# Separate rings for the down and up rows, a second test for left-out rows, and weight transfers of 2 MB

**Profiler page.** How to read it: one execution, slowest core, us unless ns; L and a number is a source line. 1 busy time by engine, 2 the same in 40 slices (tenths; PEclk the granted TensorE clock), 3 DMA queues, 4 the chain that set the end, 5 groups by cost and what they waited for, 6 DMA issues and landing times.

```text
span 931.7 us, 5793 instructions; the slowest of 8 cores (913.6 to 931.7 us)
## 1 busy us (share of the span) xinstructions
PE 579.9 (62%) x2352; PEld 181.5 (19%) x2352; DVE 216.5 (23%) x362; ACT 47.2 (5%) x95; POOL 201.2 (22%) x133
## 2 busy tenths in 40 slices
PE   4766778977666666655666677656543436445547
PEld 1211233423111111111112122111111112111112
DVE  1000010200000100001000106632555454654462
ACT  0200010110000000000000111000000000000000
POOL 0000000000000000000000000123886676785570
PEclk9999999999999999998999999967777777777777
DMA  9999999999999999999999999996999899999992
GB/s 286 339 338 342 332 340 337 343 342 338 339 342 334 345 342 336 339 342 344 336 342 337 340 339 336 343 332 231 294 334 345 309 317 317 340 340 328 315 319 97
DMA packets 47563, 302.51 MB, mean 325 GB/s; under 512 B 10214, under 2 KB 10470, under 8 KB 10842
## 3 DMA queue, kind: packets, MB, share of 16 engines
q1 hardware_dynamic: 28960, 207.64, 65.6%
q0 software_dynamic: 18576, 94.50, 29.9%
HBM read 341.32 MB, written 0.52 MB: 367 GB/s over the span
## 4 chain that ended last, share of the span: by engine, by line
DMA 84%; PE 10%; issue 3%; POOL 2%; SPq 1%; DVE 0%; another core or an unknown queue 0%; ACT 0%; POOLq 0%; DVEq 0%
DMA slot<-stream 63%; DMA slot<-up,expert 16%; PE bank L603 5%; DMA slot<-down,expert 5%; PE bank L417 3%; PE bank L342 2%; POOL slot L324 2%; SPq L284 1%; DVE x L995 0%; DVE gate L994 0%; ACT L742 0%; ACT gate L739 0%; DVE diag L970 0%; SPq L288 0%
## 5 line engine op out<-in xcount | busy, mean ns | idle before, releaser
L342 PE MATMUL bank<-slot,cond_rep 128*64 128x512 f32 x768 | 203.1, 655 | 122.0 <-DMA slot<-stream 121.8
L324 POOL DMA_INDIRECT slot<-down,expert x64 | 90.2, 1409 | 667.7 <-PE bank L342 618.3
L603 PE MATMUL bank<-slot,diag 128*64 128x512 f32 x512 | 145.2, 727 | 136.6 <-DMA slot<-up,expert 133.7
L342 PE MATMUL bank<-slot,h_t 128*64 128x512 f32 x448 | 106.5, 602 | 45.8 <-DMA slot<-stream 44.7
L324 POOL DMA_INDIRECT slot<-up,expert x63 | 106.4, 1689 | 40.6 <-issue 18.0
L983 DVE CUSTOM_DVE_ANT_0 products_a<-slot,h_rows 128x2048 f32<-128x2048 f32 x32 | 73.4, 2293 | 130.1 <-DMA slot<-down,expert 130.0
L342 PEld LDWEIGHTS bank<-slot,cond_rep 128*64 128x64 f32 x768 | 50.5, 145 | 268.0 <-DMA slot<-stream 185.3
L603 PEld LDWEIGHTS bank<-slot,diag 128*64 128x64 f32 x512 | 45.8, 167 | 236.1 <-issue 217.1
L983 DVE CUSTOM_DVE_ANT_0 products_b<-slot,h_rows 128x2048 f32<-128x2048 f32 x32 | 73.2, 2288 | 8.0 <-DMA slot<-down,expert 7.8
L342 PEld LDWEIGHTS bank<-slot,h_t 128*64 128x64 f32 x448 | 28.7, 136 | 118.2 <-DMA slot<-stream 66.8
L342 PE MATMUL bank<-slot,m_t 128*64 128x512 f32 x128 | 31.0, 605 | 19.1 <-DMA slot<-stream 18.4
(11 more groups left out here) (153 smaller groups left out, 196.7 us busy)
## 6 DMA issues: line engine op xcount, KB each, us to landing
slot<-stream SPq DMA_DIRECT2D x194, 1024.0 KB, 33.9
xr<-x_rows SPq DMA_DIRECT2D x1, 1024.0 KB, 13.3
pool_wt<-pool_w SPq DMA_DIRECT2D x1, 1024.0 KB, 32.0
keys<-keys_t SPq DMA_DIRECT2D x1, 1024.0 KB, 35.7
slot<-down,expert POOLq DMA_INDIRECT x64, 21.7
slot<-up,expert POOLq DMA_INDIRECT x63, 21.0
vec<-vec_in SPq DMA_DIRECT2D x1, 488.5 KB, 3.3
out<-x SPq DMA_DIRECT2D x1, 256.0 KB, 2.2
```

Of the source, the lines that this page charges most:

```text
L324: pool.indirect_dma_start(slot[q % RING][:, :], None, down if kind == "down" else up, bass.IndirectOffsetOnAxis(ap=expert[:, column(n):col ...
L342: mm = pe.matmul(bank[b][h * T:(h + 1) * T, :], lhs(cc), w[:, c, h, :], start=(cc == 0 and not opened), stop=(cc == 2 * count - 1))
L603: mm = pe.matmul(bank[g][h * T:(h + 1) * T, :], diag[n // PER % DIAGS][:, n % PER, :], rows[:, h * BANK:(h + 1) * BANK], start=(n == 0), s ...
```

**Old kernel.**

| what | value |
|---|---|
| median of 3 runs | 933.52 us (932.42 to 934.5) |
| the profiled execution's own time | 933.49 us |
| its span, slowest core | 931.7 us |
| spans of the 8 cores | 913.6 to 931.7 us |
| busy: TensorE matmul / VectorE / GpSimd / ScalarE | 579.9 / 216.5 / 201.2 / 47.2 us |
| moved by DMA | 302.51 MB, mean 325 GB/s |

**Reference program.**

```python
def peer_ffn(h, w_query, sub_keys, expert_down, expert_up):
    q = (hf @ w_query).reshape(n_tok, PEER_HEADS, 2, PEER_HALF)
    s = jnp.einsum('nhpd,hpkd->nhpk', q, sub_keys)
    sv, si = lax.top_k(s, PEER_TOPK)
    ...
    top, pos = lax.top_k(cand, PEER_TOPK)
    idx = jnp.take_along_axis(cidx, pos, axis=-1)
    gate = jax.nn.softmax(top, axis=-1)
    ...
        u = expert_down[ib]
        a = jnp.einsum('td,thkd->thk', hb, u)
        act = (jax.nn.gelu(a, approximate=False) * gb)
        vv = expert_up[ib]
        return jnp.einsum('thk,thkd->td', act, vv)

# setup_inputs scales what it drew:
    factors = {'b_ada': 8.0, 'norm1_g': 6.721, 'q_norm_g': 8.0, 'k_norm_g': 8.0, 'attn_sinks': 8.0,
               'pool_scale': 3.853, 'norm2_g': 8.0, 'w_query': 3.842, 'sub_keys': 3.865,
               'expert_down': 4.283, 'expert_up': 3.845}
    # norm2_g is 1 + 0.05 * normal, expert_down is D ** -0.5 * normal, before the factor
```

**Modification.** Four things change. The weight stream goes in 97 transfers of 2 MB into six pairs of slots. The down rows get a ring of 11 places (seven buffers that earlier stages have left, and four slots of the stream) and the up rows a ring of 8 slots; the first three groups of down rows are issued ahead of the first up rows, and each later group three ahead. `h2_rows` is written by TensorE into four PSUM banks, after the second round of sub-scores, and VectorE reads it there. The row numbers of the up rows are made after the GELU of their group: a row whose product of GELU and softmax weight is zero is left out. ScalarE now writes the diagonals.

```diff
+LEAD = 3
+GATHERS = [("down", n) for n in range(PER * LEAD)]
 for _g in range(PICK_GROUPS):
     GATHERS += [("up", PER * _g + n) for n in range(PER)]
-GATHERS[-1:] = [("up_half", 0), ("up_half", 1)]
+    if _g + LEAD < PICK_GROUPS:
+        GATHERS += [("down", PER * (_g + LEAD) + n) for n in range(PER)]
+LEFT = [n % RING for n in range(N_TILES - RING, N_TILES)]
+HOMES = 7
+DOWN_RING, UP_RING = HOMES + 4, RING - 4
...
+        homes = [home_xr, home_mod, home_xn2, home_last, home_h2t, home_keys, home_query]
+        down_row = homes + [slot[s] for s in LEFT[:4]]
+        up_row = [slot[s] for s in LEFT[4:]]
...
+        h2_rows = ctx.enter_context(nc.psum_tensor("h2_rows", [P, 4 * BANK], F32))
...
-                    for n in range(a, b):
+                    for n in range(a, b, 2):
                         if n >= RING:
-                            sp.wait_ge(tile_used, n - RING + 1)
-                        sp.dma_start(slot[n % RING][:, :], stream[n]).then_inc(tile_landed[n % RING], 16)
+                            sp.wait_ge(tile_used, n - RING + 2)
+                        sp.dma_start(slot_pair[n % RING // 2][:, :], stream[n // 2])\
+                          .then_inc(pair_landed[n % RING // 2], 16)
...
+                for kind, n in GATHERS:
+                    if kind == "down":
+                        s = n % DOWN_RING
+                        if n % (PICKS // 2) == 0:
+                            pool.wait_ge(experts_ready, n // (PICKS // 2) + 1)
+                        if n >= DOWN_RING:
+                            pool.wait_ge(dots_done, n - DOWN_RING + 1)
+                        elif n >= HOMES:
+                            pool.wait_ge(tile_used, N_TILES - RING + n - HOMES + 1)
+                        elif homes[n] is home_mod:
+                            pool.wait_ge(cols_done, 4)
+                        elif homes[n] is home_h2t:
+                            pool.wait_ge(h2r_done, 1)
+                        elif homes[n] is home_keys:
+                            pool.wait_ge(sub_done, 2)
...
                     else:
+                        s = n % UP_RING
+                        if n % PER == 0:
+                            pool.wait_ge(ups_chosen, n // PER + 1)
+                        if n >= UP_RING:
+                            pool.wait_ge(ups_done, n - UP_RING + 1)
+                        else:
+                            pool.wait_ge(tile_used, N_TILES - UP_RING + n + 1)
...
+                pe.wait_ge(sub_copied, 2)
+                for cc in range(C):
+                    mm = pe.transpose(h2_rows[:, cc * P:(cc + 1) * P], h2_t[:, cc, :], ident)
+                mm.then_inc(h2r_done, 1)
+                product("gate2_0", 2, cond_lhs, t0=5, opened=True)
...
+                    act.wait_ge(acts_ready, k + 1)
+                    if k >= DIAGS:
+                        act.wait_ge(ups_done, PER * (k - DIAGS + 1))
+                    for n in range(PER):
+                        act.activation(diag[k % DIAGS][:, n, :], v("token"), ACT.Identity,
+                                       scale=acts[:, PER * k + n:PER * k + n + 1]).then_inc(diag_ready, 1)
...
                     dve.wait_ge(gelu_done, k + 1)
-                    step(dve.tensor_tensor(acts[:, cols], gelus[:, cols], weights[:, picks_of(k)], ALU.mult))
...
+                    dve.tensor_tensor(acts[:, cols], gelus[:, cols], weights[:, picks_of(k)], ALU.mult)\
+                       .then_inc(acts_ready, 1)
+                    dve.wait_ge(acts_ready, k + 1)
+                    step(dve.tensor_scalar(no_up[:, :], acts[:, cols], 0.0, float(N_EXPERTS), ALU.is_equal, ALU.mult))
+                    step(dve.tensor_tensor(up_f[:, :], expert_all[:, picks_of(k)], no_up[:, :], ALU.add))
+                    dve.tensor_copy(up_rows[:, cols], up_f[:, :]).then_inc(ups_chosen, 1)
...
-                    if n % PER == 0 and n:
-                        weighted(n // PER - 1)
-                weighted(PICK_GROUPS - 1)
+                    if n % PER == PER - 1:
+                        weighted(n // PER)
```

More of the change, by code:

```diff
@@ L80, in column @@
     return n // TOPK * TOPK + n // PER % 4 + n % PER * 4
-GATHERS = [("down", n) for n in range(PER)]
+LEAD = 3
+GATHERS = [("down", n) for n in range(PER * LEAD)]
 for _g in range(PICK_GROUPS):
-    if _g + 1 < PICK_GROUPS:
-        GATHERS += [("down", PER * (_g + 1) + n) for n in range(PER)]
     GATHERS += [("up", PER * _g + n) for n in range(PER)]
-GATHERS[-1:] = [("up_half", 0), ("up_half", 1)]
+    if _g + LEAD < PICK_GROUPS:
[3 more added lines that the diff above has]
+DOWN_RING, UP_RING = HOMES + 4, RING - 4
 FINAL = [(0, 0, BANK), (1, 0, BANK // 2), (1, BANK // 2, BANK)]
-PLACE = {what: N_TILES + n for n, what in enumerate(GATHERS)}
 VEC = [("c", C), ("b_shift1", C), ("b_scale1", C), ("b_shift2", C), ("b_scale2", C), ("g1", C), ("g2", C),
@@ L126, in build @@
         cond_rep = at("cond_rep", [P, C, T], o + 6 * KB + 512)
+        home_mod = at("home_mod", [P, D], o + 10 * KB + 512)
         mod_row = [at(f"mod_row{k}", [P, 2, BANK], o + (10 + 4 * k) * KB + 512) for k in range(2)]
@@ L137, in build @@
         sq2 = at("sq2", [P, HALF], o + 20 * KB)
-        products_a = at("products_a", [P, D], o + 16 * KB)
+        home_xn2 = at("home_xn2", [P, D], o + 16 * KB)
+        home_h2t = at("home_h2t", [P, D], o)
+        home_keys = at("home_keys", [P, D], o + 24 * KB)
         keys = at("keys", [P, 2 * PH, NK], o + 24 * KB)
@@ L159, in build @@
         k_t = at("k_t", [P, NKV, P], o + 50 * KB + 512)
-        h2_rows = at("h2_rows", [P, D], o)
+        home_xr = at("home_xr", [P, D], o)
+        home_query = at("home_query", [P, D], o + 8 * KB)
         q_rows = [at(f"q_rows{b}", [P, BANK], o + (8 + 2 * b) * KB) for b in range(2)]
@@ L176, in build @@
         key_ij = at("key_ij", [P, 2, 2, TOPK], o + 35 * KB + 512)
-        expert_f = at("expert_f", [P, 2, TOPK], o + 35 * KB + 768)
+        expert_f = at("expert_f", [P, 4, TOPK], o + 41 * KB)
         no_row = at("no_row", [P, 2, TOPK], o + 37 * KB + 640)
+        down_f = at("down_f", [P, 2, TOPK], o + 35 * KB + 768)
+        up_rows = at("up_rows", [P, PICKS], o + 41 * KB + 256, U32)
+        no_up = at("no_up", [P, PER], o + 41 * KB + 512)
+        up_f = at("up_f", [P, PER], o + 41 * KB + 576)
         expert = at("expert", [P, PICKS], o + 36 * KB, U32)
-        half_f = at("half_f", [P, 2], o + 37 * KB + 512)
-        half_row = at("half_row", [P, 2], o + 37 * KB + 544, U32)
         top = at("top", [P, 4, TOPK], o + 36 * KB + 256)
@@ L186, in build @@
         acts = at("acts", [P, PICKS], o + 37 * KB + 256)
-        products = [products_a, at("products_b", [P, D], o + 42 * KB)]
+        products = [at("products_a", [P, D], o + 16 * KB), at("products_b", [P, D], o + 24 * KB)]
+        home_last = at("home_last", [P, D], o + 42 * KB)
         DIAGS = 3
@@ L190, in build @@
         o += 51 * KB + 512
-        slot = [at(f"slot{s}", [P, TILE], o + 8 * KB * s) for s in range(RING)]
+        slot_pair = [at(f"slot_pair{s}", [P, 2 * TILE], o + 16 * KB * s) for s in range(RING // 2)]
+        slot = [slot_pair[s // 2][:, s % 2 * TILE:(s % 2 + 1) * TILE] for s in range(RING)]
+        homes = [home_xr, home_mod, home_xn2, home_last, home_h2t, home_keys, home_query]
+        down_row = homes + [slot[s] for s in LEFT[:4]]
+        up_row = [slot[s] for s in LEFT[4:]]
         def v(name):
@@ L213, in build @@
         w_sum, w_inv = vector(4), vector(4)
-        bank = [ctx.enter_context(nc.psum_tensor(f"bank{b}", [P, BANK], F32)) for b in range(8)]
+        low_banks = [ctx.enter_context(nc.psum_tensor(f"bank{b}", [P, BANK], F32)) for b in range(4)]
+        h2_rows = ctx.enter_context(nc.psum_tensor("h2_rows", [P, 4 * BANK], F32))
+        bank = [*low_banks, *(h2_rows[:, b * BANK:(b + 1) * BANK] for b in range(4))]
         def blocks(b, n):
@@ L226, in build @@
         x_taken, x1_loaded = sem("x_taken"), sem("x1_loaded")
-        tile_landed = [sem(f"tile_landed{s}") for s in range(RING)]
+        pair_landed = [sem(f"pair_landed{s}") for s in range(RING // 2)]
         tile_used = sem("tile_used")
@@ L256, in build @@
         h2_even, h2_odd = sem("h2_even"), sem("h2_odd")
-        h2r_done, h2r_copied = sem("h2r_done"), sem("h2r_copied")
+        h2r_done = sem("h2r_done")
         qr_copied, qrt_done, qrt_copied = sem("qr_copied"), sem("qrt_done"), sem("qrt_copied")
@@ L260, in build @@
         experts_ready, top_ready, top_exp = sem("experts_ready"), sem("top_ready"), sem("top_exp")
-        row_landed = [sem(f"row_landed{s}") for s in range(RING)]
+        down_landed = [sem(f"down_landed{s}") for s in range(DOWN_RING)]
+        up_landed = [sem(f"up_landed{s}") for s in range(UP_RING)]
+        acts_ready = sem("acts_ready")
         dots_done, gelu_done, diag_ready, ups_done = (sem("dots_done"), sem("gelu_done"), sem("diag_ready"),
                                                       sem("ups_done"))
```

(76 more changed lines are left out.)

**Predicted.** The kernel was taken to be bound by what its DMA engines move; 933.5 - 62 (bytes) + 3 (later start) + 5 (unevenness), less rounding and a little from earlier first gathers, was given as 873 us, range 852 to 893.

**After the run.** Run time went down by 6.4%.

The kernel after takes 876.67 us (median of 10 runs, 874.42 to 884.57) against 936.77 us for the kernel before in the same sessions. The ratio is 0.9358, 95% interval 0.933 to 0.9387: some 60 us less. The forecast was 873 us.

A forecast was written before the change was run, and what follows sets the result against it.

The forecast's parts named there:

- 44% of the fetched up rows meet a GELU of zero: 20.8 MB, 62 us: Up-row gathers: 44% of about 47 MB left out, 20.8 MB; at 335 GB/s that is 62 us, all on the path.
- The other side: ScalarE's GELU leaves tiny values, nothing is skipped, end near 938 us; chances given: same 0.03, slower 0.04.
- The 2 MB transfers leave the stream as it is and only start TensorE 3 us later, and the early down rows only change places with stream tiles: Weight stream: saturated stream unchanged, TensorE starts some 3 us later; early down rows only swap places with stream tiles.
- What else the change adds is off the path or small: Per group of four picks: VectorE about 10.6 us, eight GpSimd gather issues 10.3 us, against 13.5 us of DMA.
- The round trip through GELU is off the path: Each pick group: about 1.4 us through GELU and row numbers, within VectorE's 10.6 us against DMA's 13.5 us.
- Unequal counts of left-out rows take some 5 us of the gain back: DMA engines serving unequal counts of left-out rows may give back about 5 us.
- The hole in the DMA traffic before the first up rows stays: At 640 to 660 us, share 0.75: stays, since ScalarE reaches its first GELU only after the last gate2 product.
- the mended end: End of the kernel: mending it, with no half rows, is worth 1 or 2 us.
- rounding and earlier first gathers: Final sum: rounding and a little from earlier first gathers taken off, no separate size given.

**Why the predicted time was right, and which steps missed.**

The main cause of the measured outcome: the kernel is bound by what the DMA engines move, and the second test (an up row is left out where the product of GELU and softmax weight is zero) leaves out 20.2 MB of up rows (software queue of core 6: 95.84 MB before, 75.62 MB after). With that test alone taken away and all the rest of the change in place the kernel took 933.82 us, ratio 1.0002 to the kernel before; with it the ratio is 0.9358. The test is worth 60 us, and 20.2 MB at 340 GB/s are 59 us.

- *44% of the fetched up rows meet a GELU of zero: 20.8 MB, 62 us.* It held: 20.2 MB, which is 42%, and 60 us. The other side, GELU leaving tiny values and nothing being skipped, did not come.
- *The 2 MB transfers leave the stream as it is and only start TensorE 3 us later, and the early down rows only change places with stream tiles.* The later start came (on core 6 the first product begins at 12.54 us instead of 9.58), but the rest of this step failed. Alone in the kernel before, the 2 MB transfers took it to 0.9909 (8.5 us less, give or take 3), and taken out of the kernel after they cost 15 us (0.9519 against 0.9358), give or take 7. The plain rate, 340 to 343 GB/s on core 6 from 100 to 600 us, explains some 5 us of either. What was missed is that the stream and the gathers share the DMA engines packet by packet. From 592 to 610 us, with work on both queues, the stream passed 304 packets and the gathers 305 in the kernel after, and 491 and 492 with 1 MB transfers. The Trainium skill, page "DMA: Bandwidth & Descriptors", section "Queues, rings and completion order", says that each DMA engine goes round robin between the queues that have work, packet by packet; these counts agree. The same section of the Trainium skill gives a packet as some 9 to 17 descriptors; the turns measured here are shorter, one packet of the profile with 8 or 16 KB each. In the same 18 us the stream thus moved 4.44 MB with 2 MB transfers and 3.58 MB with 1 MB ones. On core 7 its last product ended at 642 us in the kernel before, at 651 us with 1 MB transfers in the kernel after, where the down rows start earlier, and at 635 us with 2 MB transfers. The first GELU and the first up rows wait for that end.
- *What else the change adds is off the path or small.* This failed in size: without the second test, rings, lead, the new order and `h2_rows` in PSUM cost 9 us (1.0002 against 0.9909 for the 2 MB transfers alone), give or take 5. One place where it shows is the end of the kernel: on core 6 the DMA share from 880 to 900 us is 0.53 without the second test and 0.90 in the kernel before. In that run GpSimd also waited 133.5 us in 48 waits for TensorE to free an up slot. That the ring of eight up slots is the reason was not tried alone, so the cause of these 9 us stays open.
- *The round trip through GELU is off the path.* True with the down rows three groups ahead, and only so. With one group ahead the kernel took 1031.74 us (1.1055), GpSimd standing 283.4 us for row numbers. The lead is what makes the test affordable; that it saves time without the test, no run shows.
- *Unequal counts of left-out rows take some 5 us of the gain back.* With nearly the same bytes, the left-out rows in a fixed even pattern, the ratio was 0.9252 against 0.9358, 10 us less, give or take 6, and the DMA share of core 6 from 660 to 830 us rose from 0.96 to 1.00. So unevenness costs time, by the middle of the interval twice the term. But the term was meant as a cost of the change, and this is not shown: the kernel before left down and up rows out unevenly too, its share on core 6 from 680 to 820 us was the same 0.96, and it was not run with evenly spread rows.
- *The hole in the DMA traffic before the first up rows stays.* It did: on core 2 the share from 640 to 660 us was 0.75 before and 0.78 after, and on core 6 it was 0.67 from 630 to 640 us. With the first GELU ahead of the gate2 products the latter was 0.99 and the kernel took 873.54 us, a gain of some 4 us whose interval overlaps that of the kernel after.

So the time was near, 873 us for 876.67 (as a ratio 0.935 for 0.9358), and in part by luck. The terms as written, 933.5 - 62 + 3 + 5, come to 879.5 us. The last 6.5 us were taken off for the mended end (1 or 2 us), rounding and earlier first gathers, and nothing read from the kernel before shows so much. And two misses cancel: the gain of the larger transfers (8.5 us alone) and the cost of the rest (9 us). Only the term of the bytes was right by itself.

**What to carry to other kernels.**

Where DMA is busy from end to end, count bytes first: 20.2 MB less were 60 us, and everything else together was nothing, since what the larger transfers gained the other parts lost. A test that saves transfers but needs a result first must come with enough other transfers in flight to cover its round trip; here, with down rows fetched three groups ahead or one, it was the difference between a ratio of 0.936 and one of 1.106. When two queues compete, look at their packet sizes: transfers of 2 MB instead of 1 MB gave the urgent one 70.9% of the engines' time instead of 55.9%. And compare a core with itself: the slowest core before and the slowest after were different ones, and a hole in the DMA traffic that seemed to have closed (share 0.75 before, 0.96 after) was still there on the core that had shown it (0.78).

**What the runs showed of the hardware.**

- GpSimd issues a gather in 0.99 us or in 1.9 to 3.0 us. In the kernel before both occur, and the long ones fall on VectorE's dots. GpSimd and VectorE in the timelines of the kernel before, core 2:

```profile
675.41 0.99 POOL L324 DMA_INDIRECT slot<-up,expert  x1 [0.30 <-PE bank L603]
676.71 2.21 POOL L324 DMA_INDIRECT slot<-down,expert  x1 [0.30 <-issue]
679.22 2.87 POOL L324 DMA_INDIRECT slot<-down,expert  x1 [0.30 <-issue]
```

```profile
675.76 2.29 DVE L983 CUSTOM_DVE_ANT_0 products_a<-slot,h_rows 128x2048 f32<-128x2048 f32 x1 [10.57 <-DMA slot<-down,expert]
...
678.93 2.29 DVE L983 CUSTOM_DVE_ANT_0 products_b<-slot,h_rows 128x2048 f32<-128x2048 f32 x1 [0.34 <-DMA slot<-down,expert]
```

  Each of the two long ones ends 0.87 us after the dot beside which it began. With `h2_rows` in PSUM all 64 up gathers take 984 to 992 ns, and GpSimd is busy for 126.8 us instead of 201.2. The 2 MB transfers alone leave it at 198.4 us. The Trainium skill, page "SBUF — State Buffer", section "🔬 SBUF: two separate sides", says that a VectorE operation with two SBUF inputs and a GpSimd operation that reads SBUF exclude each other on a shared pair of ports; the lines above agree with it, though no run moved `h2_rows` alone. What it cost in time no run shows; GpSimd was 2% of the chain before and 1% after.
- A larger transfer lowered TensorE's granted clock. On core 6 it was 0.99 from 100 to 600 us with 1 MB transfers in either kernel, and 0.92 (kernel before) and 0.94 (kernel after) with 2 MB ones; it is the mean over two levels, 2.4 and 1.2 GHz. TensorE's busy time there was 348.18 us before and 362.24 us after. It works on two tiles in a row and then stands longer, 3.48 us before one such pair at 336 us. At a DMA share of 1.00 this cost nothing: the stream ended earlier.
- Two queues that both have work take turns on the DMA engines, one packet each, whatever the packets carry: 304 to 305 packets with up to 16 KB in a packet of the stream, 491 to 492 with 8 KB (core 6, 592 to 610 us). In the second of these runs 1,064 packets of that stretch begin 3 or 4 ns before another one ends, and 1,006 of those pairs are of different queues.
- A row that a gather leaves out keeps its packet, as one of a few bytes. On core 6 the kernel after moves 20.2 MB less than the same kernel without its second test, which is some 2,470 rows of 8 KB. Both have 33,450 packets, but those under 512 B are 2,470 more, 10,878 against 8,408.
